# Local attention of both token blocks as one unit of mixed work between the dense products

## The diff under test

Mixer B becomes one unit for both token blocks. Its scores go to all four banks of `mix` at slot 16, one bank for each pair of query half and kv head, with the four chunks side by side. One reduction over the four banks, one set of row operations on 16 columns and 16 exponentials follow. The weights lie in `probs` and `logits`, and are turned at slot 20 in four banks, to `probs_t` and `sq`. All outputs are made at slot 23, one bank for each block. The turned tiles of mixer C (TC, TJ) move from slot 17 to 14. Normalising takes four products for the whole unit instead of two and one for the two blocks.

```diff
-ATTN = [("B", 0), ("B", 1), ("C", 0), ("C", 1)]
+ATTN = [("B", None), ("C", 0), ("C", 1)]
+CHUNKS = SEQ // CHUNK
-    return 2 if ATTN[i][0] == "B" else ATTN[i][1] + 1
+    return 4 if ATTN[i][0] == "B" else ATTN[i][1] + 1
-PE_AT = {..., "idx1": 13, "TC": 17, "TJ": 17,
+PE_AT = {..., "idx1": 13, "TC": 14, "TJ": 14,
-S_AT = [14, 19, 23, 25]
-T_AT = [17, 22, 25, 27]
-Y_AT = [19, 23, 27, 28]
+S_AT = [16, 23, 25]
+T_AT = [20, 25, 27]
+Y_AT = [23, 27, 28]
...
+    uses += [((stage, 0, k), k) for stage in "ST" for k in range(4)]
+    uses += [(("Y", 0, tb), 2 + tb) for tb in range(TB)]
+    for i in (1, 2):
+        uses += [(("S", i, k), k) for k in range(2)]
+    uses += [(("T", 1, 0), 2), (("Y", 1), 0), (("T", 2, 0), 2), (("T", 2, 1), 3), (("Y", 2), 2)]
...
-        weights_b = probs[:].rearrange("p h (a k) -> p (h a) k", a=2)
+        weights_b = [t[:].rearrange("p h (a k) -> p (h a) k", a=2) for t in (probs, logits)]
+        turned_b = [probs_t[:], sq[:].rearrange("p v (h q) -> p v h q", h=4)]
...
# ScalarE, exps
-                    for odd in range(2):
-                        bank = mix_bank("S", i, odd)
-                        for part in range(4):
-                            h, n = 4 * odd + part, chunk_keys(tb, part % 2)
+                    for k in range(4):
+                        odd, kv = divmod(k, 2)
+                        bank = mix_bank("S", i, k)
+                        for c in range(CHUNKS):
+                            h, n = CHUNKS * k + c, chunk_keys(c // 2, c % 2)
...
# VectorE, softmax_in and softmax_out
-                    s_in = mix[:, first:first + 2, :].rearrange("p o (x k) -> p (o x) k", k=P)
+                    s_in = mix[:, first:first + 4, :].rearrange("p o (x k) -> p (o x) k", k=P)
...
-                    parts = [(weights_b[:, cc::2, 0:chunk_keys(tb, cc)], factor[:, cc::2]) for cc in range(2)]
                 else:
-                    parts = [(weights_b, factor)]
+                    parts = []
+                    for odd in range(2):
+                        by_chunk = weights_b[odd].rearrange("p (v c) k -> p v c k", c=CHUNKS)
+                        r = factor.rearrange("p (o v c) -> p o v c", o=2, c=CHUNKS)[:, odd]
+                        parts += [(by_chunk[:, :, 0, 0:CHUNK], r[:, :, 0]), (by_chunk[:, :, 1:, :], r[:, :, 1:])]
...
# TensorE, outputs at slot 23
+                            pe.wait_ge(*mid_in.nth(l, 32))
+                            for t in range(TB):
+                                bank = mix_bank("Y", i, t)
+                                pe.wait_ge(*mix_is_free(l, "Y", i, t)).then_inc(alone_pe, 1)
...
# TensorE, scores at slot 16
                         for kv in range(2):
-                            for cc in range(2):
-                                c = 2 * tb + cc
+                            for c in range(CHUNKS):
                                 for odd in range(2):
...
-                                    bank, part = mix_bank("S", i, odd), 2 * kv + cc
+                                    bank = mix_bank("S", i, 2 * odd + kv)
```

More of the change, by code:

```diff
@@ L134, in main_uses @@
     return uses
-PE_AT = {"latT": 5, "TI": 5, "kv": 8, "wT": 8, "TK": 8, "idx0": 11, "TQ": 11, "idx1": 13, "TC": 17, "TJ": 17,
+PE_AT = {"latT": 5, "TI": 5, "kv": 8, "wT": 8, "TK": 8, "idx0": 11, "TQ": 11, "idx1": 13, "TC": 14, "TJ": 14,
          "spatial": 12, "mixed": 12, "yaT": 13, "ydT": 14}
-S_AT = [14, 19, 23, 25]
-T_AT = [17, 22, 25, 27]
-Y_AT = [19, 23, 27, 28]
+S_AT = [16, 23, 25]
+T_AT = [20, 25, 27]
+Y_AT = [23, 27, 28]
 INDEXED_AT = (12, 15)
@@ L154, in mixer_uses @@
              (("TQ", 0), 2), (("TQ", 1), 3), (("spatial",), 1), (("mixed",), 2),
-             (("yaT",), 3), (("idx", 1, 0), 0), (("idx", 1, 1), 1), (("S", 0, 0), 0), (("S", 0, 1), 1),
+             (("yaT",), 3), (("idx", 1, 0), 0), (("idx", 1, 1), 1),
              (("ydT", 0), 2), (("ydT", 1), 3), (("TC",), 0), (("TJ", 0), 1)]
[L157 to L163, removed]
+    uses += [((stage, 0, k), k) for stage in "ST" for k in range(4)]
[3 more added lines that the diff above has]
+    uses += [(("T", 1, 0), 2), (("Y", 1), 0), (("T", 2, 0), 2), (("T", 2, 1), 3), (("Y", 2), 2)]
     uses += turned("mT") + turned("h2T")
@@ L203 @@
            22: (1, 5, 7), 23: (1, 7, 8)}
-DVE_STEPS = 122
+DVE_STEPS = 117
 class Signal:
@@ L266, in trunk_kernel @@
         top8 = sb("top8", [P, 8])
-        row = sb("row", [P, 8, 8])
+        row = sb("row", [P, 8, 16])
         za = probs_t[:].rearrange("p t h q -> p t (h q)")
@@ L352, in trunk_kernel @@
         ya_ready = signal("ya_ready", 1)
-        y_hi = signal("y_hi", 2 + len(ATTN))
+        y_hi = signal("y_hi", 3 + len(ATTN))
         indexed = signal("indexed", 2)
@@ L887, in exps @@
                     nc.scalar.activation(row[:, 3, :], row[:, 2, :], ACT.Exp)
-                    for odd in range(2):
-                        bank = mix_bank("S", i, odd)
-                        for part in range(4):
-                            h, n = 4 * odd + part, chunk_keys(tb, part % 2)
-                            e = nc.scalar.activation(weights_b[:, h, 0:n], mix[:, bank, part * P:part * P + n], ACT.Exp,
+                    for k in range(4):
[3 more added lines that the diff above has]
+                            h, n = CHUNKS * k + c, chunk_keys(c // 2, c % 2)
+                            e = nc.scalar.activation(weights_b[odd][:, CHUNKS * kv + c, 0:n],
+                                                     mix[:, bank, c * P:c * P + n], ACT.Exp,
                                                      scale=SCALE, bias=row[:, 1, h:h + 1], accum_out=row[:, 4, h:h + 1])
@@ L977, in steps @@
                         for k in range(turned_blocks(i)):
-                            drain(l, probs_t[:, k], "T", i, k, src=by4(mix[:, mix_bank("T", i, k), :]))
-                    if s == Y_AT[i]:
-                        if i == 2:
+                            dst = turned_b[k // 2][:, k % 2] if m == "B" else probs_t[:, k]
+                            drain(l, dst, "T", i, k, src=by4(mix[:, mix_bank("T", i, k), :]))
+                    if s == Y_AT[i] and m == "B":
+                        for t in range(TB):
+                            y_high(l, y_h_hi[:, :, tok(t)], 1.0, "Y", i, t, k=4).then_inc(y_hi.sem, 1)
+                    elif s == Y_AT[i]:
+                        if i == 1:
                             act.wait_ge(*main_is_full(l, "out", "A", 1, 1))
-                        k = 4 if m == "B" else 2
-                        y_high(l, Y[m][0][:, 0:k, tok(tb)], 1.0, "Y", i, k=k, n=k * P).then_inc(y_hi.sem, 1)
+                        y_high(l, y_ac_hi[:, :, tok(tb)], 1.0, "Y", i, n=2 * P).then_inc(y_hi.sem, 1)
                 if s == WO:
@@ L1259, in softmax_in @@
                 m, tb = ATTN[i]
-                heads = 8 if m == "B" else 4
-                for odd in range(2):
-                    dve.wait_ge(*mix_is_full(l, "S", i, odd))
+                for k in range(4 if m == "B" else 2):
+                    dve.wait_ge(*mix_is_full(l, "S", i, k))
                 if m == "B":
                     first = mix_bank("S", i, 0)
-                    s_in = mix[:, first:first + 2, :].rearrange("p o (x k) -> p (o x) k", k=P)
-                    r0, r1, r2 = (row[:, k, :].rearrange("p (x c) -> p x c", c=2) for k in range(3))
-                    sink = sinks[:].rearrange("p o k -> p (o k)").unsqueeze(2).to_broadcast([P, 4, 2])
+                    s_in = mix[:, first:first + 4, :].rearrange("p o (x k) -> p (o x) k", k=P)
+                    r0, r1, r2 = (row[:, k, :].rearrange("p (x c) -> p x c", c=CHUNKS) for k in range(3))
+                    sink = sinks[:].rearrange("p o k -> p (o k)").unsqueeze(2).to_broadcast([P, 4, CHUNKS])
                     step(l, nc.vector.tensor_reduce(row[:, 0, :], s_in, AX_X, ALU.max))
@@ L1281, in softmax_in @@
                     dve.wait_ge(*mix_is_drained(l, "S", i, odd))
-                step(l, nc.vector.tensor_reduce(row[:, 0, 0:heads], logits[:, :, 0:keys(tb)], AX_X, ALU.max))
-                nc.vector.tensor_scalar(row[:, 1, 0:heads], row[:, 0, 0:heads], -SCALE, None, ALU.mult
+                step(l, nc.vector.tensor_reduce(row[:, 0, 0:4], logits[:, :, 0:keys(tb)], AX_X, ALU.max))
+                nc.vector.tensor_scalar(row[:, 1, 0:4], row[:, 0, 0:4], -SCALE, None, ALU.mult
                                         ).then_inc(row_max.sem, 1)
@@ L1287, in softmax_out @@
                 m, tb = ATTN[i]
-                heads = 8 if m == "B" else 4
+                heads = 4 * CHUNKS if m == "B" else 4
                 total, factor = row[:, 4, 0:heads], row[:, 6, 0:heads]
                 if m == "B":
-                    for odd in range(2):
-                        dve.wait_ge(*mix_is_drained(l, "S", i, odd))
+                    for k in range(4):
+                        dve.wait_ge(*mix_is_drained(l, "S", i, k))
                     step(l, nc.vector.tensor_tensor(row[:, 5, :], total, row[:, 3, :], ALU.add))
```

(57 more changed lines are left out.)

## The computation

```python
qc = q.reshape(Bsz, n_chunks, CHUNK, B_KV_HEADS, groups, HEAD_DIM)   # 4 chunks, 2 kv heads, 4 heads each
kb, vb = band(kc), band(vc)                 # keys and values of this chunk and the one before
scores = jnp.einsum('bcqhgd,bckhd->bchgqk', qc, kb) * (HEAD_DIM ** -0.5)
scores = jnp.where(valid, scores, -jnp.inf)
m = jnp.maximum(jnp.max(scores, axis=-1, keepdims=True), sink)
p = jnp.exp(scores - m)
probs = p / (jnp.sum(p, axis=-1, keepdims=True) + jnp.exp(sink - m))
out = jnp.einsum('bchgqk,bckhd->bcqhgd', probs, vb)
# mixer C, after it: top-64 keys per query picked by an indexer, then softmax attention over them
```

## Baseline

| what | value |
|---|---|
| median of 3 runs | 810.29 us (810.26 to 810.98) |
| profiled execution, its own time | 810.33 us |
| span in the profile | 808.6 us |
| TensorE matmul (PE) busy | 801.9 us, 99% |
| weight load (PEld) busy | 657.2 us, 81% |
| VectorE (DVE) busy | 555.5 us, 69% |
| ScalarE (ACT) busy | 407.0 us, 50% |
| mean DMA rate | 179 GB/s |
| chain that ended last | PE 89%, DVE 6%, POOL 2% |

### Profiler output for the unedited kernel

One profiled execution on the slowest core, in us unless ns is written; L12 is line 12 of the kernel. 1 busy time (PEld: TensorE's weight loads), 2 busy tenths in 40 slices (PEclk: granted clock), 3 DMA queues, 4 the chain that ended last, 5 costly groups with the idle time before them and its releaser, 6 DMA issues.

```text
span 808.6 us, 10234 instructions
## 1 busy us (share of the span) xinstructions
PE 801.9 (99%) x3872; PEld 657.2 (81%) x3872; DVE 555.5 (69%) x820; ACT 407.0 (50%) x561; POOL 56.5 (7%) x103
## 2 busy tenths in 40 slices
PE   8999999999999999999999999999999999999998
PEld 6887788778888888888888877888788888888886
DVE  7798988867586544565578878799575754565444
ACT  6865646554364443443376656555543543444431
POOL 5734000000000000000004100000000000000000
PEclk9999999999999999999999999999999999999999
DMA  8763536545456645656573625464446555656541
GB/s 307 207 192 128 173 130 230 174 156 193 143 185 208 204 161 184 202 188 208 133 255 119 224 79 183 155 235 157 156 156 209 189 175 175 206 191 200 165 156 52
DMA packets 99552, 144.38 MB, mean 179 GB/s; under 512 B 11688, under 2 KB 62640, under 8 KB 99504
## 3 DMA queue, kind: packets, MB, share of 16 engines
q1 hardware_dynamic: 99504, 143.73, 54.5%
HBM read 142.54 MB, written 1.05 MB: 178 GB/s over the span
## 4 chain that ended last, share of the span: by engine, by line
PE 89%; DVE 6%; POOL 2%; issue 1%; DMA 1%; ACT 1%; SPq 0%; DVEq 0%; POOLq 0%; ACTq 0%
PE big L1573 18%; PE big L1577 17%; PE big L1576 17%; PE mix L1577 10%; PE mix L1573 10%; PE mix L1576 10%; DVE w_lo L1082 2%; PE mix L1959 1%; PE mix L1617 1%; POOL rstd L652 1%; PE mix L1716 1%; DMA pos_i<-in_positions 1%; PE mix L1641 1%; POOL logits L692 1%; PE mix L1663 1%
## 5 line engine op out<-in xcount | busy, mean ns | idle before, releaser
L763 ACT ACTIVATE w_hi<-w_raw 128x2048 fp32r<-128x2048 f32 (+2 forms) x140 | 254.9, 1826 | 168.5 <-DMA w_raw<-in_w_gate_up 88.5
L1082 DVE TENSOR_TENSOR w_lo<-w_raw,w_hi 128x2048 fp32r<-128x2048 f32 (+3 forms) x142 | 304.7, 2160 | 30.7 <-ACT w_hi L763 28.8
L1573 PE MATMUL big<-w_hi,act_hi 128*128 128x512 f32 (+2 forms) x476 | 184.6, 388 | 1.5 <-DVE w_lo L1082 1.4
L1577 PE MATMUL big<-w_hi,act_lo 128*128 128x512 f32 (+2 forms) x476 | 181.5, 381 | 0.0
L1576 PE MATMUL big<-w_lo,act_hi 128*128 128x512 f32 (+2 forms) x476 | 181.5, 381 | 0.0
L1573 PE MATMUL mix<-w_hi,act_hi 128*128 128x512 f32 x352 | 137.4, 390 | 0.0
L1577 PE MATMUL mix<-w_hi,act_lo 128*128 128x512 f32 x352 | 137.1, 389 | 0.0
L1576 PE MATMUL mix<-w_lo,act_hi 128*128 128x512 f32 x352 | 136.9, 389 | 0.0
L1573 PEld LDWEIGHTS big<-w_hi,act_hi 128*128 128x128 f32 x476 | 89.5, 188 | 21.7 <-DVE w_lo L1082 2.8
L1359 DVE TENSOR_TENSOR y_h_lo<-mix,y_h_hi 128x256 fp32r<-128x256 f32 x44 | 16.6, 420 | 128.0 <-ACT y_h_hi L993 128.0
L1577 PEld LDWEIGHTS big<-w_hi,act_lo 128*128 128x128 f32 x476 | 89.5, 188 | 17.2
(11 more groups left out here) (211 smaller groups left out, 713.1 us busy)
## 6 DMA issues: line engine op xcount, KB each, us to landing
w_raw<-in_w_in SPq DMA_DIRECT2D x44, 1024.0 KB, 5.2
w_raw<-in_w_gate_up SPq DMA_DIRECT2D x88, 512.0 KB, 4.8
w_raw<-in_w_down SPq DMA_DIRECT2D x22, 1024.0 KB, 4.9
w_raw<-in_w_o SPq DMA_DIRECT2D x8, 1024.0 KB, 5.0
w_raw<-in_b_w_out SPq DMA_DIRECT2D x4, 1024.0 KB, 6.0
w_raw<-in_w_in SPq DMA_DIRECT2D x4, 512.0 KB, 4.1
w_raw<-in_a_w_out SPq DMA_DIRECT2D x4, 512.0 KB, 4.1
w_raw<-in_d_w_out SPq DMA_DIRECT2D x4, 512.0 KB, 4.3
```

The costliest lines, as they stand in the source:

```text
L763: nc.scalar.activation(high(u)[:, a:b], arrived(u)[:, a:b], ACT.Copy).then_inc(hi_ready, 1)
L1082: nc.vector.tensor_tensor(low(u)[:, a:b], arrived(u)[:, a:b], high(u)[:, a:b].bitcast(F32), ALU.subtract).then_inc(lo_ready, 1)
L1573: ins = nc.tensor.matmul(dst[:, 0:w], xh, wh, start=first and n == 0, stop=False)
L1577: ins = nc.tensor.matmul(dst[:, 0:w], xl, wh, start=False, stop=end)
```

## On the chip

Change in run time: +0.61%.

The changed kernel takes 816.08 us as the median of six runs (813.91 to 816.51), the kernel before 810.44 us (809.94 to 811.79): a ratio of 1.0061, 95% interval 1.005 to 1.0072. It became slower, by 0.6%.

A forecast was written before the change was run, and what follows sets the result against it. The prediction took TensorE to bound the kernel; 0.4 to 1.2 us gained from fewer groups, with work leaving VectorE and ScalarE off the path and bursts fitting, gave 809.7 us, range 808.4 to 811.8.

The forecast's parts named there:

- TensorE bounds the kernel and no matrix product goes: Whole span: TensorE busy 99%, PE 89% of the chain; the same products are issued, in larger groups.
- One group fewer per layer gives 0.4 to 1.2 us: Between dense products: one group fewer saves TensorE 0.2 to 0.6 us per layer, 0.4 to 1.2 us in all.
- The bursts fit, with about 1 us to spare: After VectorE's four-bank reduction: split begins near 110.3 us, ends near 112.7, needed about 113.9, about 1 us spare.
- ScalarE's share to spare: In the two attention stretches ScalarE was said to have 36 and 52% of the time to spare.
- If the burst pushes a split past its slot, 1 to 2 us once or twice per layer, near 813 us: Late weight split: TensorE waits 1 to 2 us once or twice per layer, near 813 us; slower by over 0.2%: 0.15.
- the price: Forecast cost of a late split: TensorE waits 1 to 2 us once or twice per layer, ending near 813 us.

## Looking back

### Why the prediction was wrong

**The main cause.** The change puts sixteen exponentials in a row on ScalarE, ahead of the split of output D's weights (ScalarE rounds them to their high part, and VectorE needs that for the low part). VectorE works in order and stood 2.78 us for that split in layer one and 2.77 us in layer two. It therefore came late to the normalising of mixer B's weights at slot 19, which both the turn at slot 20 (their transposition on TensorE) and, through the merges behind it, the next dense product wait for. TensorE stood 1.62 and 1.97 us at the turn. With the sixteen exponentials moved behind that split, VectorE stood 2.2 us for the next split instead and the kernel took 812.58 us instead of 816.08. With them cut in two halves, each behind a weight split, and nothing else altered, VectorE stood for no split, the turn waited for nothing, and the kernel took 809.21 us.

The Trainium skill's page "DVE: scalar operands, raw-bit mode, write accounting and state across instructions" says in "Flops that outlive an instruction" that VectorE's queue is one in-order queue. The trace agrees: in the changed kernel VectorE did nothing from 115.27 to 118.05 us, though the next rounds of the top-k search, which stand behind the split in its order, need only what VectorE itself had finished by 115.3 us.

**"TensorE bounds the kernel and no matrix product goes": right.** PE's busy time moved from 801.9 to 802.9 us; the loss is in waits and in slower turns.

**"One group fewer per layer gives 0.4 to 1.2 us": consistent, and covered up.** With the exponentials in halves, so that no wait stands at the turn, the kernel took 809.21 us against 810.28 us before, ratio 0.9989 (0.998 to 0.9998), which is 1.07 us. The traces of these two kernels, which start slot 13 of layer one at 83.00 and 82.85 us, have 0.35 us of it from there to slot 23 of layer one and 0.79 us from there to slot 23 of layer two. Part of it is visible: the scores take 1.99 us in one group instead of twice 1.09 in two. How much is the group and its first product was not isolated.

**"The bursts fit, with about 1 us to spare": here it failed.** The forecast checked one split, that of slot 18 behind the four-bank reduction, and had it begin near 110.3 us. It began at 111.35 us in an execution that was 1.25 us late by then (a GpSimd instruction near 23 us had run 2 us longer), so that sum was good, and TensorE had no wait there. But in the sum it set the burst of exponentials, which it put at 5 us or more, against no split at all. ScalarE's share to spare, 36 and 52% in the two stretches, had stood in for the question of what lies behind the burst in ScalarE's order. The burst took 5.4 us, began only when the row maxima came, and the split behind it belonged to slot 19.

**"If the burst pushes a split past its slot, 1 to 2 us once or twice per layer, near 813 us": the right way in, too cheap and with the wrong end.** The split of slot 19 was not late for TensorE. It made VectorE late, and the wait came at slot 20, at the turn. Moving the turn from slot 20 to 21 made the kernel slower still, 818.88 us, with waits of 2.85 and 3.22 us for the merges of output D, which free the next product's PSUM bank and stand behind the normalising on VectorE, and with a lower clock after them. Letting the merges and the split go first, with the turn at slot 22, gave 811.69 us although VectorE stood the same 2.8 us for the split.

**What the price left out.** The granted clock fell after the 1.97 us wait: over the 12 us around layer two's turn it was 0.86 on average, and the sixteen turns took 3.25 us. With spare products in the wait it stayed at 1.00 and the turns took 1.75 us; whether that made the kernel quicker (815.01 us, in runs that overlap with the change's) is not shown, since the spare products outlast the waits. So there are waits of 1.6 and 2.0 us, 1.5 us of slow turns, 0.3 us at the first two dense products after these, and 0.3 us at a dense product that came late after the turn in layer one (134.91 us, 0.54 us after the one before it instead of 0.23): about 5.7 us. Between the traces of the change and of the kernel with the exponentials in halves, the way from slot 13 of layer one to slot 23 of layer two differs by 5.9 us (2.21 us in layer one and 3.72 from there). Against the kernel before the change loses 4.8 us there, since the 1.1 us that it saves are set off. The medians differ by 5.6 us. The clock does not fall in every execution: the mean granted clock of the change's six runs goes from 0.997 to 1.000. How often it falls, and in how many of the runs the GpSimd instruction near 23 us took 2 us longer, stays open.

**That the scores came too late is not the cause.** With the scores one slot earlier the kernel took 820.97 us: ScalarE stood 7.7 us for the row maxima and held up a weight split that TensorE then waited 3.7 us for.

### What to carry to other kernels

Before a burst is put on an engine that also feeds the main pipeline, go down that engine's program order from the burst and list what stands behind it, then do the same on the engine that this feeds; an idle share of half says nothing about it. When an engine waits, ask what else would have waited a moment later for the same late engine, since moving the first waiter away may only uncover the second. Cut in two pieces between the splits the burst left the kernel 1.1 us under the kernel before; in one piece, ahead of a split, it put it 5.6 us over.

### What the runs showed that was not expected

- A wait of under 2 us on TensorE can bring the clock down: after 1.97 us in layer two the turns went to half pace, 1.2 GHz, within half a microsecond (0.22 to 0.43 us a pair), while after 1.62 us in layer one, with the same work ahead of it, they did not. With the turn at slot 21, waits of 2.85 and 3.22 us were each followed by eight dense products at 0.43 us instead of 0.23. With the scores one slot earlier, a wait of 3.7 us was followed by dense products at 0.43 us instead of 0.23, and the granted clock from 112 to 126 us was 0.76.
- One GpSimd operation on 128x2 elements near 23 us took 0.73 us in six of the eight profiled executions and 2.73 or 2.85 us in two, with the same program up to there. The traces show a difference: in the two, one of VectorE's weight splits (w_lo, 2.29 us) had begun 0.15 and 0.02 us before the GpSimd operation; in the six it began 0.09 to 0.52 us after it. In those six the GpSimd operation that follows began within the split and took 1.81 to 2.24 us, against 0.38 in the two. So about 2 us fall on whichever GpSimd operation begins within the split, and only on the first of them do they hold up the rest. No run moved the split to test it. The slow one moved all that follows by about 1.25 us, a fifth of the 6.04 us between the two traces, so a difference of two traces has to be read from where the two programs part. The changed kernel, then the kernel before:

```profile
22.79 2.29 DVE L1088 TENSOR_TENSOR w_lo<-w_raw,w_hi 128x2048 fp32r<-128x2048 f32 x1 [0.24 <-ACT w_hi L764]
22.94 2.73 POOL L653 TENSOR_TENSOR rstd<-ms,minus_half 128x2 f32<-128x2 f32 x1
...
23.04 0.73 POOL L652 TENSOR_TENSOR rstd<-ms,minus_half 128x2 f32<-128x2 f32 x1
23.43 2.29 DVE L1082 TENSOR_TENSOR w_lo<-w_raw,w_hi 128x2048 fp32r<-128x2048 f32 x1 [0.79 <-ACT w_hi L763]
```

- A wait named "issue" in the profile can be a wait on another engine: here it was VectorE's normalising, as the two timelines side by side show.
